# A hybrid backbone layer on eight cores: 32 modulation tiles go from TensorE's projections to ScalarE, VectorE and one column sum each

### Which function is being tuned?

```python
mod_x = (jax.nn.silu(c) @ ada_w[l] + ada_b[l]).reshape(-1, 6, D_MODEL)[:, :, None, :]
hx = _modulate(x, norm1_g[l], mod_x[:, 0], mod_x[:, 1])
px = hx @ w_in[l]
...
qk = jax.nn.silu(_conv1d_w3(p[..., OFF_Q:OFF_V], qk_w, qk_b))
h_lat, h_ctx = _mlstm_bidirectional(ctx_parts, lat_parts, not last)
y_x = _merge(px, _mlstm_out(h_lat, px, mnorm_g[l], w_m_out[l]),
             _shortconv_branch(px, sc_conv_w[l], sc_conv_b[l], w_c_out[l]), w_o[l])
x = x + mod_x[:, 2] * y_x
hx = _modulate(x, norm2_g[l], mod_x[:, 3], mod_x[:, 4])
x = x + mod_x[:, 5] * _conv_ffn(hx, w_up[l], ff_conv_w[l], ff_conv_b[l], w_down[l], rows)
```

### What does the change do?

The 32 late and gate5 tiles are no longer split, and TensorE no longer multiplies with them. They get raw buffers of their own (the fourth of the old ones and a fifth), the other weights of the heads take turns in three. ScalarE multiplies each of the 8 blocks of 128 x 128 in place by its column of the conditioning vector, VectorE adds the halves of the tile three times (8 blocks to 4, 2, 1) into `sums`, and TensorE sums the partitions with a matmul against a column of ones, four tiles at a time. Gate5's row is then spread with `ones` against a diagonal. All eight gate5 tiles are done in the heads as well. The centre taps of the k and q convolutions are made by ScalarE, the side taps stay on VectorE. The broadcasts of the rows m and a go from GpSimd's queue to SyncE's, in order with the weights; `turn_h` moves back by one item; some scratch buffers are shared.

```diff
+SUMS = H * LATE + KT
+SLOTS = 6
+PER_PAIR = 2 * SUMS // H
+SUM_BUFS = (RAW - 1, RAW)
+WEIGHED_AT = {("v", 0, 0): 0, ("v", 2, 0): 1, ("v", 4, 0): 2, ("v", 6, 0): 3, ("v", 8, 0): 4, ("k", 0, 1): 5, ("o", 0, 1): 6,
+              ("k", 0, 0): 7 - PER_PAIR}
+SUMMED_EARLY = {("v", 1, 0): 0, ("v", 3, 0): 1, ("v", 6, 0): 2, ("v", 7, 0): 3, ("k", 1, 1): 5, ("k", 0, 0): 6 - PER_PAIR}
+SUMMED_LATE = {("v", 9, 0): 4, ("k", 1, 0): 7 - PER_PAIR}
+LOADED_BEHIND = {("q", 1): (0, 1), ("q", 0): (2 - PER_PAIR, 3 - PER_PAIR, 4 - PER_PAIR, 5 - PER_PAIR),
+                 ("v", 0): (6 - PER_PAIR, 7 - PER_PAIR)}
...
     for g in range(H):
-        order = [("k", part) for part in range(PARTS["k"])]
-        if g % 2 == 0 and g:
+        order = [("k", part) for part in range(PARTS["k"])] + [("q", 0), ("o", 0)]
+        if g:
             order.append(("late_cols", 0))
-        order += [("late", 0), ("q", 0), ("o", 0), ("late", 1)]
         if g % 2 == 0:
             order += [("v", part) for part in range(PARTS["v"])]
-        items += [(kind, g, part) for kind, part in order + [("late", 2)]]
+        items += [(kind, g, part) for kind, part in order]
...
-        ("v", 2): ("turn_h -1",), ("v", 5): ("turn 0",)}
-ODD = {("k", 0): ("outer -1",), ("k", 1): ("out0 -1", "out1 -1", "norm -1"), ("q", 0): ("turn_h -1",)}
+        ("v", 3): ("turn_h -1",), ("v", 5): ("turn 0",)}
+ODD = {("k", 0): ("outer -1",), ("k", 1): ("out0 -1", "out1 -1", "norm -1"), ("o", 0): ("turn_h -1",)}
...
+            b = w % (RAW - 1) if 0 <= w < TILE["mgm", KT - 1] - TILE["k", 0] else n % RAW
+            table[n] = take(n, b, b)
+        for q in LOAD_SUMS.get(n, ()):
+            table[N_W + q] = take(N_W + q, SUM_BUFS[q % 2], SUM_BUFS[q % 2])
...
 (TensorE)
-                for entry in last_entries(ENTRY["late", q, part] for q in (g - 2, g - 1) for part in range(LATE)):
-                    pe.wait_ge(*drained(entry))
-                modulation_columns(("late_cols", g), mrow, 0, 2 * LATE)
+                pe.wait_ge(summed, g * GROUP)
+                for i in range(GROUP):
+                    ins = mm(ps[:, e % RING, i:i + 1], sums[:, ((g - 1) * GROUP + i) % SLOTS, :], ones[:, 0:1],
+                             start=True, stop=True)
+                ins.then_inc(full, 1)
...
-                    ins = mm(ps[:, B_T + half, :], select5[:, :], mrow5[:, half * 512:(half + 1) * 512],
+                    ins = mm(ps[:, B_T + half, :], ones[:, :], gate5_diag[:, 4 * half:4 * half + 4, :],
...
-            for item in WO_ITEMS[-BESIDE_NORM:]:
-                modulation(item, 0, 1)
+            pe.wait_ge(xres_ready, KT)
+            gate_row()
             pe.wait_ge(diag_ready, 1)
             mm(ps[:, B_G, 0:WIN], ones[:, :], diag[:, :, :], start=True, stop=True).then_inc(r2_spread, 1)
-            pe.wait_ge(xres_ready, KT)
             turn_x1()
-            gate_row()
...
 (ScalarE)
+            def weigh_tile(i):
+
+                w = raw(N_W + i)
+                act.wait_ge(*loaded(N_W + i))
+                for k in range(KT):
+                    ins = nc.scalar.mul(w[:, k], w[:, k], cs[:, k, 0:1])
+                ins.then_inc(weighed, 1)
...
+                        nc.scalar.copy(kc_raw[:, 1:1 + TC], bank(e, TC))
+                        need(act, turned, 3 * g)
+                        need(act, s_full, g)
+                        weight, bias = tap_of(1, KT + g)
+                        fn(k_t[:, T:TA], bank(e, TC), ACT.Identity, scale=weight, bias=bias).then_inc(freed[e % RING], 1)
+                        for q in range(2):
+                            act.wait_ge(*drained(e - 1 - q))
+                        fn(rows4(k_t[:, 0:T]), k_raw[:, :, 1:1 + GRID], ACT.Identity, scale=weight,
+                           bias=bias).then_inc(kmid_ready, 1)
...
+                    fn(q_c[:, :], src[:, LAT:LAT + WIN], ACT.Identity, scale=weight, bias=bias).then_inc(qmid_ready, 1)
...
 (VectorE)
+            def sum_tile(i):
+
+                w = raw(N_W + i)
+                dve.wait_ge(weighed, i + 1)
+                chain.step(vec.tensor_tensor(w[:, 0:4], w[:, 0:4], w[:, 4:8], ALU.add))
+                chain.step(vec.tensor_tensor(w[:, 0:2], w[:, 0:2], w[:, 2:4], ALU.add))
+                if i >= SLOTS:
+                    dve.wait_ge(full, ENTRY["late_cols", (i - SLOTS) // GROUP + 1] + 1)
+                vec.tensor_tensor(sums[:, i % SLOTS, :], w[:, 0], w[:, 1], ALU.add).then_inc(summed, 1)
...
-                    conv3(k_t[:, T:TA], lambda k: kc_raw[:, k:k + TC], kw, p_(QKB + KT + g))
-                    conv3(rows4(k_t[:, 0:T]), lambda k: k_raw[:, :, k:k + GRID], kw, p_(QKB + KT + g), kconv_ready)
+                    dve.wait_ge(kmid_ready, g + 1)
+                    side_taps(k_t[:, T:TA], lambda k: kc_raw[:, k:k + TC], KT + g)
+                    side_taps(rows4(k_t[:, 0:T]), lambda k: k_raw[:, :, k:k + GRID], KT + g, kconv_ready)
...
 (SyncE)
-                if i >= FRAW:
-                    sp.wait_ge(*lo_done(n - FRAW))
-                elif n >= RAW and i < RAW:
-                    sp.wait_ge(*lo_done(n - RAW))
+                if BEFORE[n] is not None:
+                    sp.wait_ge(*taken(BEFORE[n]))
                 sp.dma_start(raw(n).rearrange("p k n -> p (k n)"), wts[n]).then_inc(loaded(n)[0], 16)
...
-            for n in range(N_ALL):
+            for n in range(N_W):
                 weight_load(n)
+                if n == TILE["q", 1]:
+                    broadcast_rows(0)
+                for i in LOAD_SUMS.get(n, ()):
+                    weight_load(N_W + i)
+                if n in BROADCAST:
+                    broadcast_rows(BROADCAST[n])
```

More of the change, by code:

```diff
@@ L105, with sums_of, sum_at @@
 EVEN = {("k", 1): ("turn -1",), ("k", 2): ("outer -1",), ("q", 0): ("out0 -1", "out1 -1"), ("v", 0): ("norm -1",),
-        ("v", 2): ("turn_h -1",), ("v", 5): ("turn 0",)}
-ODD = {("k", 0): ("outer -1",), ("k", 1): ("out0 -1", "out1 -1", "norm -1"), ("q", 0): ("turn_h -1",)}
[L110 to L115, removed]
+        ("v", 3): ("turn_h -1",), ("v", 5): ("turn 0",)}
+ODD = {("k", 0): ("outer -1",), ("k", 1): ("out0 -1", "out1 -1", "norm -1"), ("o", 0): ("turn_h -1",)}
+COLS_AT = 2
 TAIL = {2: ("turn",), 3: ("outer",), 4: ("out0", "out1"), 5: ("norm",), 6: ("turn_h",)}
+def sums_of(g, which):
+    return [i for i in (PER_PAIR * (g // 2) + q for q in which) if 0 <= i < SUMS]
+def sum_at(table, kind, g, part):
+    return sums_of(g, [table[kind, part, g % 2]]) if (kind, part, g % 2) in table else []
 def steps_behind(kind, g, part):
@@ L155, in plan @@
     for kind, g, part in HEAD_ITEMS:
-        if part == 0 or kind == "late":
-            add((kind, g, part) if kind == "late" else (kind, g), TILES.get(kind, 1), PARTS.get(kind, 1))
+        if part == 0:
+            add((kind, g), TILES.get(kind, 1), PARTS.get(kind, 1))
             assert kind != "v" or tile["v", g] % WS < WS - 1
@@ L164, in plan @@
         add(("wm", j))
-    for item in WO_ITEMS:
-        add(item)
+    for j in range(KT):
+        add(("wo", j))
     add(("a", 0))
@@ L174, in plan @@
     add(("d", FT - 1), entries=0)
+    weights = len(last)
+    for i in range(SUMS):
+        tile[("late", i // LATE, i % LATE) if i < H * LATE else ("gate5", i - H * LATE)] = weights + i
     return tile, entry, last
@@ L202, with buffers, take @@
 TILE, ENTRY, LAST = plan()
-N_ALL = len(LAST)
+N_W = len(LAST)
+N_ALL = N_W + SUMS
 DOWN = {TILE["d", f]: f for f in range(FT)}
-SHARED = [n for n in range(N_ALL) if LAST[n] is None]
-BEFORE_CONV = [TILE["late", g, 1] for g in range(H)]
+SHARED = [n for n in range(N_W) if LAST[n] is None]
+LOAD_SUMS = {TILE[kind, g]: sums_of(g, which) for (kind, odd), which in LOADED_BEHIND.items() for g in range(odd, H, 2)}
+LOAD_SUMS.update({TILE["mgm", q]: sums_of(H, LOADED_BEHIND[kind, 0]) for q, kind in ((1, "q"), (3, "v"))})
+BROADCAST = {TILE["q", g]: g - 1 for g in range(2, H)}
+BROADCAST[TILE["mgm", 1]] = H - 1
+def buffers():
+    buf, before, count, user = [], {}, [], {}
+    loads = [0] * (RAW + 1 + FRAW)
+    def take(n, b, sem):
+        before[n], user[b] = user.get(b), n
+        loads[sem] += 1
+        return b, sem, loads[sem]
+    table = {}
+    for n in range(N_W):
+        i, w = n - TILE["a", 0], n - TILE["k", 0]
+        if i >= 0:
+            b = i % FRAW if i % FRAW < RAW else RAW + 1 + i % FRAW - RAW
+            table[n] = take(n, b, RAW + 1 + i % FRAW)
+        else:
+            b = w % (RAW - 1) if 0 <= w < TILE["mgm", KT - 1] - TILE["k", 0] else n % RAW
+            table[n] = take(n, b, b)
+        for q in LOAD_SUMS.get(n, ()):
+            table[N_W + q] = take(N_W + q, SUM_BUFS[q % 2], SUM_BUFS[q % 2])
+    return table, before
+BUFFER, BEFORE = buffers()
 def by_pool(n):
@@ L221, in by_pool @@
     return n == TILE["c", 0] or n > TILE["b", 0] and n % 2 == 0
-LO_POOL = [by_pool(n) for n in range(N_ALL)]
-LO_COUNT = [sum(q == LO_POOL[n] for q in LO_POOL[:n + 1]) for n in range(N_ALL)]
+LO_POOL = [by_pool(n) for n in range(N_W)]
```

(82 more changed lines are left out.)

114 lines of the change are left out of this document (58 added, 56 removed).

### Where does the old version spend its time?

One profiled execution on the slowest core, in us unless ns is written; L12 is line 12 of the kernel. 1 busy time (PEld: TensorE's weight loads), 2 busy tenths in 40 slices (PEclk: granted clock), 3 DMA queues, 4 the chain that ended last, 5 costly groups with the idle time before them and its releaser, 6 DMA issues.

```text
span 852.3 us, 18212 instructions; the slowest of 8 cores (845.8 to 852.3 us)
## 1 busy us (share of the span) xinstructions
PE 777.9 (91%) x5996; PEld 727.6 (85%) x5996; DVE 536.5 (63%) x969; ACT 376.6 (44%) x672; POOL 521.8 (61%) x622
## 2 busy tenths in 40 slices
PE   4698997889999998999999998998998988999995
PEld 3688897889899988988899988988998868888884
DVE  3588847993352668148641667148567788788875
ACT  4687634424232433225432334225435555555553
POOL 1025466899545556158434556158357769999995
PEclk9789998999999999999999999999999979999998
DMA  8884433337753355423742256423365675777760
GB/s 255 281 281 158 142 125 126 123 148 201 85 125 63 99 89 136 26 76 124 100 86 55 99 95 138 26 75 124 134 187 190 208 247 180 252 228 256 232 216 26
DMA packets 34827, 123.99 MB, mean 145 GB/s; under 512 B 4544, under 2 KB 4704, under 8 KB 34736
## 3 DMA queue, kind: packets, MB, share of 16 engines
q1 hardware_dynamic: 32480, 116.63, 40.9%
q0 software_dynamic: 2256, 6.20, 10.7%
HBM read 122.26 MB, written 0.56 MB: 144 GB/s over the span
## 4 chain that ended last, share of the span: by engine, by line
PE 48%; POOL 20%; DVE 13%; issue 9%; DMA 5%; ACT 4%; DVEq 1%; SPq 0%; ACTq 0%; POOLq 0%
POOL f_lo L1571 14%; PE ps L453 13%; PE ps L455 12%; PE ps L454 12%; DMA w_raw<-in_wts 5%; POOL w_lo L1571 5%; PE ps L606 4%; ACT w_hi L781 2%; PE ps L491 1%; PE ps L492 1%; PE ps L590 1%; DVE w_lo L1065 1%; PE ps L596 1%; DVE g_b L1141 1%; DVE k_t L1188 1%
## 5 line engine op out<-in xcount | busy, mean ns | idle before, releaser
L1571 POOL TENSOR_TENSOR w_lo<-w_raw,w_hi 128x256 fp32r<-128x256 f32 x360 | 332.4, 957 | 188.3 <-ACT w_hi L781 187.9
L453 PE MATMUL ps<-h_hi,w_hi 128*128 128x256 f32 (+2 forms) x664 | 211.1, 318 | 11.8 <-POOL w_lo L1571 9.4
L454 PE MATMUL ps<-h_lo,w_hi 128*128 128x256 f32 (+2 forms) x664 | 206.4, 311 | 0.0
L455 PE MATMUL ps<-h_hi,w_lo 128*128 128x256 f32 (+2 forms) x664 | 206.3, 311 | 0.0
L781 ACT CAST w_hi<-w_raw 128x1024 fp32r<-128x1024 f32 x145 | 150.9, 1046 | 67.2 <-DMA w_raw<-in_wts 38.1
L453 PEld LDWEIGHTS ps<-h_hi,w_hi 128*128 128x128 f32 x664 | 128.0, 193 | 19.8 <-issue 13.5
L455 PEld LDWEIGHTS ps<-h_hi,w_lo 128*128 128x128 f32 x664 | 128.4, 193 | 6.4
L454 PEld LDWEIGHTS ps<-h_lo,w_hi 128*128 128x128 f32 x664 | 128.2, 193 | 6.0
L1065 DVE TENSOR_TENSOR w_lo<-w_raw,w_hi 128x1024 fp32r<-128x1024 f32 x55 | 71.8, 1306 | 77.1 <-ACT w_hi L781 75.1
L453 PE MATMUL ps<-w_hi,h_hi 128*128 128x256 f32 x320 | 90.6, 283 | 5.1 <-POOL w_lo L1571 4.6
L454 PE MATMUL ps<-w_lo,h_hi 128*128 128x256 f32 x320 | 90.0, 281 | 0.0
(11 more groups left out here) (275 smaller groups left out, 1726.1 us busy)
## 6 DMA issues: line engine op xcount, KB each, us to landing
w_raw<-in_wts SPq DMA_DIRECT2D x179, 512.0 KB, 4.3
f_raw<-in_wts SPq DMA_DIRECT2D x32, 512.0 KB, 4.7
x_in<-in_x SPq DMA_DIRECT2D x4, 512.0 KB, 8.5
x_in<-in_x SPq DMA_DIRECT2D x1, 2048.0 KB, 12.9
m_bc<-m_rows POOLq DMA_DIRECT2D x16, 128.0 KB, 8.5
a_bc<-a_rows POOLq DMA_DIRECT2D x16, 128.0 KB, 10.5
x_in<-in_ctx SPq DMA_DIRECT2D x1, 1024.0 KB, 7.4
x_win<-in_x POOLq DMA_DIRECT2D x1, 1024.0 KB, 10.7
```

What stands on the lines that cost most here:

```text
L453: mm(dst, s_hi, m_hi, start=first, stop=False)
L454: mm(dst, s_hi, m_lo, start=False, stop=False)
L455: return mm(dst, s_lo, m_hi, start=False, stop=last)
L1571: ins = gp.tensor_tensor(slots(n)[1][:, part], raw(n)[:, part], slots(n)[0][:, part].bitcast(F32), ALU.subtract)
```

### What were the times without the change?

| | value |
|---|---|
| time, median of 3 | 854.68 us |
| profiled execution | 853.93 us, span of core 0 852.3 us |
| TensorE busy | 777.9 us (91%) |
| VectorE, ScalarE, GpSimd busy | 536.5, 376.6, 521.8 us |

### What did the forecast say?

TensorE was taken to bound the kernel in the heads. Gains of 23 (late tiles), 6 (gate5 tiles) and 5 (waits), less 2 (new sums) and 3 (latency), gave 29 us, so 825.5 us; range 815 to 838 us.

### Faster or slower?

Run time went down by 2.9%.

The kernel after takes 830.14 us, the median of 4 runs (829.30 to 831.16), against 855.07 us before (a fourth run is in this median); the ratio is 0.9705, with a 95% interval of 0.9681 to 0.9729. That is 24.9 us faster, where 29 had been forecast. In the later runs, whatever the kernel, the cores of one die or both were often granted a lower clock, so their times are given from runs without it or as a ratio to the kernel before run beside them, and their stretches from the cores without it.

A forecast was written before the change was run, and what follows sets the result against it.

The forecast's parts named there:

- 23 + 5: In the heads: 23 us for 24 late tiles coming off TensorE, and 5 us of waits going with the tiles.
- The step that TensorE bounds the heads: Heads, 255 to 640 us: TensorE busy 370.7 of 385.0 us, so 24 x 0.96 = 23 us come off the path.
- The waits of 6.2, 3.9 and 2.0 us: TensorE's waits in the heads for GpSimd's low halves (6.2) and VectorE's columns (2.0); 3.9 us stood at convolutions and norm.
- The step that 5 us of waits go with them: Mostly heads: 5 us of TensorE's waits go, as GpSimd loses most of the low halves of 32 tiles.
- The step of 6 us for the six gate5 tiles behind the heads: At the output projection: 6 x 0.96 = 6 us off TensorE; the last two gate5 tiles only fill the norm's wait.
- The step that takes off 3 us for latency, three raw buffers and SyncE: Convolutions, norm and weight loads: less TensorE work as cover, three raw buffers of four, SyncE's queue standing; 3 us lost.
- The new work found room: ScalarE and VectorE have room: scaling a tile 2.4 us instead of a 1.05 cast, three adds about 1.22 us.
- The 2 us for the new sums: New column sums and the taller gate row were to cost about 2 us.
- SyncE's sums and broadcasts delayed no weight: Slower case: SyncE stands for a sum or broadcast, weights 6 us late in eight heads, about 873 us; slower 0.04.

### Why the forecast of 825.5 us held, and which of its steps did not

The time, 830.1 us, lies in the range of 815 to 838, and faster was right. But the heads gave 36.3 us where 23 + 5 had been counted, 8 more, the losses elsewhere were 12 us instead of 3, 9 more, and that the two cancelled is luck. (The sum of the prediction, 854.7 - 29, is 825.7 and not 825.5.)

**The main cause.** From the first head's turn to the last one's, where 22 of the 24 late tiles sit, the kernel became 36.3 us shorter, 348.9 to 312.6, because the late tiles left the four slots (the ring) through which all split weights go; that made TensorE the only bound, so that the matmuls it no longer does counted in full. In the kernel before with these tiles neither loaded nor cast nor split, but their 16 matmuls each kept on other operands, the heads took 332.1 us: 16.8 us for the ring. With 2 of the 16 matmuls as well they took 313.5: 18.6 us for the matmuls. In the ring the same matmuls were worth nothing: with 2 of 16 kept, and the tiles loaded and split as before, the heads stayed at 346.4 to 350.7 us, and with three quarters of the tiles' low halves cut too at 346.0 to 347.6. The loads and ScalarE's work are not what the 16.8 us were for: the kernel after still loads these tiles, and ScalarE is busier in its heads (179 of 312.6 us) than without the tiles (99 of 311); in the kernel before ScalarE waits for no load in the heads. That the places are the bound is read from the chain: in front of every other head the key's cast waits for the end of the query's projection, four tiles before it, and 6.2 us pass from there to the key's start. The slot and ScalarE's order hold that cast to the same moment, and no run had more slots or another order alone, so which of the two binds is not shown.

**The step that TensorE bounds the heads, so that 24 tiles x 0.96 us are all on the path.** The price was right, 18.6 us measured for 22 tiles x 14 matmuls at 0.06 us, or 18.5, but the ground was not. A busy share of 96% at full clock did not mean that less work there is less time. The waits of 6.2, 3.9 and 2.0 us were the sign: each ended a chain that goes at its own pace, and TensorE's work merely filled it. With 14 of a tile's 16 matmuls left out and nothing else, the work came back as waits, 18.4 us for low halves instead of 6.2, and as a lower clock behind them, 0.96 to 0.98 over the heads.

**The step that 5 us of waits go with them.** This term was mis-sized: leaving the ring measured 16.8 us. I counted the waits that stood in the rows, partly, as relief of GpSimd; but GpSimd had 197 us of work in 385 and was late because it was started late. The waits in the heads came to 12.3 us in all, and went in all; the other 4.5 us are shorter busy time of TensorE, in part the lower clock behind its wait of 2.1 us (0.77 and then 0.50 over the next 4 us), and are not broken down further.

**The step of 6 us for the six gate5 tiles behind the heads.** 3.4 us were measured, from 32.8 to 29.4 us. With the tiles out of the ring and their matmuls kept (some of them shorter), this stretch took as little, 29.1 to 29.4 us, and 27.4 with 2 of 16. In the kernel after TensorE stands 2.0 us for VectorE's sum of squares at its end, which the gate5 tiles had covered.

**The step that takes off 3 us for latency, three raw buffers and SyncE.** The loss measured 12 us, of which none lies in the heads. About 7.5 us are lost ahead of them: the first head tile takes the buffer of the tile right before it, its load comes late, ScalarE stands 8.9 us for it on one core and makes the row factors behind it, and TensorE waits 1.2 to 6.6 us and then works at a lower clock (0.72 of full speed over 12 us with the wait, on one core). With the buffers rotated for seven tiles the kernel took 824.15 us, 6.0 less; by the two stretches ahead of the heads, 4.6 us came back. I had named the three buffers and weighed only the steady state, not the change from modulo 4 to modulo 3. The other 4.7 us are the FFN, which I took for untouched: two or three of VectorE's subtractions per core took 4.0 to 9.5 us instead of 1.2 to 1.8, because the FFN's weight tensors (f_hi, f_lo, f_raw) had moved by 704 bytes per partition. With 704 unused bytes put back none did, and the rest of the kernel from the norm took 164.2 us instead of 170.0; with the buffers rotated and the tensors left where they were, 19 still did.

**What held.** The new work found room: eight multiplications are 71.3 / 233 = 0.31 us each, 2.4 us a tile, as said; the three additions were 0.78 + 0.53 + 0.37 = 1.7 us instead of 1.2, and TensorE waited for them once, 2.2 to 2.8 us before the last column sums. The 2 us for the new sums fit an estimate: without 22 x 2 more matmuls at 0.06 the 313.5 us would be 310.9, and the kernel after takes 312.6. SyncE's sums and broadcasts delayed no weight in the heads so far that TensorE waited for one. The heads reach 313.5 us with all taps of the convolutions on VectorE and no column sums there, so the centre taps are not the cause of the gain; whether they had to make room for the sums is not shown.

On VectorE and GpSimd the Trainium skill, "SBUF — State Buffer", section "Who interferes with whom", says that a VectorE instruction with two SBUF inputs contends with a GpSimd instruction that reads SBUF; its "Summary: rules for kernel authors" adds that the second to issue blocks until the first has finished. By that, I estimate, this subtraction should wait at most for one of GpSimd's instructions, 0.85 us; that fits the usual 1.2 to 1.8 us here, and not the 9.5, in which twelve of them ran. There the measurement decides.

### What carries over to other kernels?

A nearly full engine is the bound only if no wait in the stretch ends a chain of its own: before pricing work taken off it, follow each wait back to what freed the slot or the buffer, and count how much of the removed work was the cover of that chain. Short tiles in a ring of few slots cost the lead they take from the long tile behind them; moving them out can be worth as much as their work. When the rotation of buffers changes, check the distance of reuse at the seam and what stands in order behind the late load, and when tensors change size, compare the durations of untouched instructions.

### What was not expected of the hardware?

- A VectorE subtraction of 128x1024 from SBUF beside a GpSimd that works without a gap took 4.0 to 9.5 us in 21 of 80 cases (ten a core) that read one tensor, and never over 2 us with all three operands 704 bytes further on (or in the kernel before). In the case looked at it ended 1.1 us after GpSimd's last instruction. Which addresses matter, and why, is open.
- Less work for GpSimd and VectorE (three quarters of the late and gate5 tiles' low halves left out) made the heads 4 us longer, 352.7 to 354.5 us. The waits grew by 1.2 us in sum, and TensorE's busy time grew by 2.4 us at a granted clock of 0.985 instead of 0.995; why the clock fell more is open.
- A wait of 3.1 us of TensorE, in the kernel before with both the matmuls and the low halves of these tiles cut, cost more than itself: over the 5.3 us behind it the granted clock was 0.68, a mixture of the levels of 1.2 and 2.4 GHz, and matmuls of 512 columns started up to 0.43 us apart instead of 0.23. When 18.5 us of matmuls alone went and the time stayed, the waits had grown by 10.4 us (from 12.3 to 22.7); this is part of the other 8. It does not follow every wait: in that kernel three of 2.7 us (core 6) were followed by a clock of 1.00.
